# The long down projection as seven quarter products, its weight sums made by GpSimd during the long attention, and raw weights for the short MLP

### Which function is being tuned?

```python
D_MODEL = 1024; D_FF = 3 * D_MODEL

def encoder_layer(x, ...):
    proj = x @ w_in + b_in
    ...                                  # RG-LRU branch and banded attention branch, gated and merged
    x = layer_norm(ALPHA * x + mix, ln1_g, ln1_b)
    hu = depthwise_conv(x @ w_up + b_up, w_ffn_conv, b_ffn_conv, FFN_CONV_PAD)
    val, gt = jnp.split(hu, 2, axis=-1)
    ffn = (jax.nn.gelu(gt) * val) @ w_down + b_down      # (S, 3072) @ (3072, 1024)
    return layer_norm(ALPHA * x + ffn, ln2_g, ln2_b)
```

### What was edited?

The hidden matrix A and the down weights B are cut in four quarters each, and the product is made of seven products of 12 steps: 84 steps of 12 matmuls. Sums of quarters of A (S1 to S4) are made by VectorE in SBUF during the down projection; sums of quarters of B (T1 to T4) are made by GpSimd in 24 pieces during the long attention and go through DRAM (`t_dram`). The products alternate between banks 0 to 3 and 4 to 7; some pairs accumulate in a bank, and VectorE adds each bank's result into `acc_down`. The first four steps are split inside the last period of the up projection. GpSimd no longer splits the value halves during the long down projection, and nothing of the down weights is saved split. The short MLP reads the raw down weights and the raw value halves and GpSimd splits them there, in place in the second half of each weight buffer. The diff, cut:

```diff
...
-STEPS = 2 * FT
+HALF_FT = FT // 2
+PRODUCTS = ("A11.B11", "A12.B21", "S2.T2", "S1.T1", "S3.T3", "S4.B22", "A22.T4")
+BANKS_OF = (0, 4, 0, 4, 0, 4, 0)
+FRESH = ("A11.B11", "A12.B21", "S1.T1")
+TILEWISE = ("A22.T4",)
+STEPS = HALF_FT * len(PRODUCTS)
 RING = 4
+RAWS = 5
 LAST_K = 2
+
+
+def first_step(name):
+
+    return HALF_FT * PRODUCTS.index(name)
+
+
+def product_of(s):
+
+    return PRODUCTS[s // HALF_FT]
+
+
+def drained(name, t):
+
+    return 4 * PRODUCTS.index(name) + t + 1
+
+
+CHUNK = 4
+S_AT = {}
+for _j in range(HALF_FT // 2):
+    S_AT[18 + 2 * _j], S_AT[19 + 2 * _j] = ("S1", _j), ("S2", _j)
+    S_AT[40 + 2 * _j], S_AT[51 + 2 * _j] = ("S3", _j), ("S4", _j)
+S_ADDS = [S_AT[_s] for _s in sorted(S_AT)]
+X_LOADS = 65
+X_HEADS = 75
+MEANS = 76
+T_COLS = 256
+T_GROUPS = HALF_FT * CH // T_COLS
+T_FIRST = 4
...
+        kept_at = {"A21": [at_w + 8192 * c for c in range(3)],
+                   "A12": [at_x + 8192 * c for c in range(3)],
+                   "A11": [at_x + 24 * 1024 + 8192 * c for c in range(3)],
+                   "A22": [at_x + 56 * 1024, at_h + 32 * 1024, at_h + 40 * 1024]}
...
+        S_HOME = {"S1": "A21", "S2": "A11", "S3": "A21", "S4": "A12"}
...
-                two_at_a_time("attn", A["w_qkv_mix"], D_MODEL, D_MODEL)
-                two_at_a_time("y_lru", A["w_lru"], SLAB, D_MODEL, lambda: load_y(0, T))
+                def load_quarters(j):
+
+                    k, c = j // 2, T_COLS * (j % 2)
+                    if j:
+                        t_stored.need(sp, 64 * j)
+                    for n, rows, at in (("B12", k, CH), ("B11", k, 0), ("B22", k + HALF_FT, CH), ("B21", k + HALF_FT, 0)):
+                        sp.dma_start(t_quarter[n][:, :], A["w_down"][rows, :, at + c:at + c + T_COLS]).then_inc(t_in.sem, 16)
+
+                def store_sums(j):
+
+                    t_made.need(sp, j + 1)
+                    for n, home in (("T1", "B12"), ("T2", "B22"), ("T3", "B11"), ("T4", "B21")):
+                        sp.dma_start(t_dram[n][j // 2, :, T_COLS * (j % 2):T_COLS * (j % 2 + 1)], t_quarter[home][:, :]).then_inc(t_stored.sem, 16)
+
+                s0 = first_slab(0, "attn")
+                for n in range(SLABS["attn"]):
+                    load(s0 + n, n % 2, A["w_qkv_mix"][n, :, :])
+                    save(s0 + n - 2, n % 2)
+                    if n < 2 and order_lru[s0 + n - 2][0] == "gates":
+                        sp.dma_start(gs_dram[blk, :, :], gs[:, :].bitcast(F32)).then_inc(gs_saved, 16)
+                    j = n - T_FIRST
+                    if j == 0:
+                        sp.wait_ge(phase_end, 3 * end_of(0, "lru"))
+                        sp.wait_ge(gs_saved, 16 * BLOCKS)
+                    if j > 0:
+                        store_sums(j - 1)
+                    if j >= 0:
+                        load_quarters(j)
...
+                def load_w(s):
+
+                    if s >= RAWS:
+                        sp.wait_ge(step_split, 2 * (s - RAWS) + 2)
+                    sp.dma_start(w_raw[s % RAWS][:, :], w_source(product_of(s).split(".")[1], s % HALF_FT)).then_inc(raw_landed[s % RAWS].sem, 16)
...
+                def fetch_mlp(free, g, n):
+
+                    slot, slab = SLOT[n], FIRST["mlp"] + 12 * g + n
+                    if n >= 2 * FG:
+                        sp.wait_ge(slab_done, free)
+                        sp.dma_start(short_raw[slot][:, :], A["w_down"][FG * g + n - 2 * FG, :, :]).then_inc(w_landed[slot], 16)
+                    elif n % 2:
+                        fetch(free, slab, slot)
+                    else:
+                        sp.wait_ge(slab_done, free)
+                        sp.dma_start(slabs[1][slot][:, :, CH:D_MODEL].bitcast(F32), w_split[slab, :, :, CH:D_MODEL]).then_inc(w_landed[slot], 16)
+                        sp.dma_start(short_raw[slot][:, 0:CH], A["w_up"][2 * FG * g + n, :, 0:CH]).then_inc(value_landed[n // 2].sem, 16)
...
+                    def sum_quarters(j):
+
+                        b11, b12, b21, b22 = (t_quarter[n][:, :] for n in ("B11", "B12", "B21", "B22"))
+                        t_in.need(pool, 64 * j + 64)
+                        order(pool.tensor_tensor(b12, b12, b11, ALU.subtract))
+                        order(pool.tensor_tensor(b22, b22, b12, ALU.subtract))
+                        order(pool.tensor_tensor(b11, b22, b11, ALU.subtract))
+                        pool.tensor_tensor(b21, b21, b22, ALU.subtract).then_inc(t_made.sem, 1)
+
+                    s0 = first_slab(q, "attn")
+                    for n in range(SLABS["attn"]):
+                        split(s0 + n, n % 2, landed(s0, n // 2, n % 2), D_MODEL,
+                              use(0, "attn", n) - 1).then_inc(split_done, 1)
+                        pool.wait_ge(split_done, s0 + n + 3)
+                        if n > T_FIRST:
+                            sum_quarters(n - T_FIRST - 1)
+                    sum_quarters(T_GROUPS - 1)
...
-                    for i in range(FAST):
-                        k = i % 2
-                        pool.wait_ge(rest_in[k][0], REST_BASE + 16 * (i // 2 + 1))
-                        if i == 1:
-                            pool.wait_ge(form_used, 7 * FAST)
-                            pool.wait_ge(form_saved[1][0], FORM_BASE + 24 * FAST)
-                        if i >= 2:
-                            pool.wait_ge(rest_saved[k][0], SAVED_BASE + 16 * (i // 2))
-                        pool.sem_inc(begun, 1)
-                        order(pool.tensor_scalar(rest[k][:, 0, :], rest_raw[k][:, :], 1.0, 1.0, ALU.mult, ALU.mult))
-                        pool.tensor_tensor(rest[k][:, 1, :], rest_raw[k][:, :], rest[k][:, 0, :].bitcast(F32),
-                                           ALU.subtract).then_inc(rest_split, 1)
...
+                def split_short(slot, width):
+
+                    head = slabs[1][slot][:, 0, 0:width]
+                    pool.sem_inc(begun, 1)
+                    order(pool.tensor_scalar(head, short_raw[slot][:, 0:width], 1.0, 1.0, ALU.mult, ALU.mult))
+                    pool.tensor_tensor(slabs[1][slot][:, 1, 0:width], short_raw[slot][:, 0:width], head.bitcast(F32),
+                                       ALU.subtract).then_inc(short_split, 1)
+
+                with order.loop(NG, 2 * FG) as g:
+                    for n in range(0, 2 * FG, 2):
+                        value_landed[n // 2].need(pool, 16 * g + 16)
+                        split_short(SLOT[n], CH)
+                    for kk in range(FG):
+                        pool.wait_ge(w_landed[DOWN_SLOT[kk]], 16 * use(1, "mlp", 2 * FG + kk, g))
+                        split_short(DOWN_SLOT[kk], D_MODEL)
...
-                        def down_tile(tt, slot, kk):
-
-                            first = down_bank(tt)
+                        def down_tile(s, t):
+
+                            name, k, slot = product_of(s), s % HALF_FT, s % RING
                             for n, (wl, xl) in enumerate(((0, 0), (0, 1), (1, 0))):
-                                for f in range(2):
-                                    last = nc.tensor.matmul(ps[:, first + f, :], H_down[slot][:, xl, (tt % 4) * P:(tt % 4 + 1) * P],
-                                                            W_down[slot][:, wl, f * CH:(f + 1) * CH],
-                                                            start=(kk == 0 and n == 0), stop=(kk == FT - 1 and n == 2))
+                                last = nc.tensor.matmul(ps[:, BANKS_OF[PRODUCTS.index(name)] + t, :],
+                                                        H_down[slot][:, xl, t * P:(t + 1) * P], w_slot(s)[:, wl, :],
+                                                        start=(name in FRESH and k == 0 and n == 0),
+                                                        stop=(k == HALF_FT - 1 and n == 2), skip_group_check=True)
                             return last
...
+                        for name in PRODUCTS:
+                            at = first_step(name)
+                            whole = HALF_FT - (LAST_K if name in TILEWISE else 0)
+                            for k in range(whole):
+                                pe.wait_ge(step_split, 2 * (at + k) + 2)
+                                for t in range(4):
+                                    if k == 0:
+                                        bank_free(name, t)
+                                    last = down_tile(at + k, t)
                                 last.then_inc(step_used, 1)
...
                     def split_step(s):
 
-                        k, slot = s % 2, s % RING
+                        slot = s % RING
                         dve.wait_ge(down_rounded, 2 * s + 1)
-                        order(V.tensor_tensor(W_down[slot][:, 1, :], raw[k][:, 0:D_MODEL], W_down[slot][:, 0, :].bitcast(F32), ALU.subtract))
+                        V.tensor_tensor(w_slot(s)[:, 1, :], w_raw[s % RAWS][:, :], w_slot(s)[:, 0, :].bitcast(F32),
```

(188 more changed lines are left out.)

319 lines of the change are left out of this document (138 added, 181 removed).

### Where does the old version spend its time?

The page is one execution under the profiler, slowest core; times in us unless marked ns, Lnnn a source line. Parts: engine busy times, 40 slices in busy tenths (PEclk is TensorE's granted clock), DMA queues, the critical chain, the costliest instruction groups (busy, mean ns, idle before and its releaser), DMA issues.

```text
span 2675.3 us, 32667 instructions
## 1 busy us (share of the span) xinstructions
PE 2601.6 (97%) x11634; PEld 2144.6 (80%) x11634; DVE 1629.2 (61%) x2037; ACT 958.3 (36%) x1346; POOL 573.8 (21%) x306
## 2 busy tenths in 40 slices
PE   8998999999999999899999999999999999999998
PEld 6887888888778878788888888877788777888886
DVE  6899756435703649888888576467642325644445
ACT  3676713213400015444444333358732312111112
POOL 3554532232133522323232022300000000000000
PEclk9999999999999999999999999999999999999999
DMA  5665644544686843444444799976656793555544
GB/s 215 206 197 169 205 177 146 184 158 164 234 344 223 301 170 148 151 179 155 175 158 171 269 384 335 354 244 222 222 189 221 258 355 142 193 193 193 194 190 159
DMA packets 199872, 571.81 MB, mean 214 GB/s; under 512 B 16167, under 2 KB 43047, under 8 KB 197712
## 3 DMA queue, kind: packets, MB, share of 16 engines
q1 hardware_dynamic: 143712, 469.75, 48.7%
q10 hardware_dynamic: 56048, 100.59, 10.6%
HBM read 338.25 MB, written 223.10 MB: 210 GB/s over the span
## 4 chain that ended last, share of the span: by engine, by line
PE 77%; DVE 10%; DMA 7%; ACT 3%; issue 1%; ACTq 0%; SPq 0%; POOL 0%; DVEq 0%; POOLq 0%
PE ps L1182 33%; PE ps L1587 14%; PE ps L1363 8%; PE ps L1537 5%; PE ps L1457 5%; PE ps L1649 4%; DMA gate_in<-gate_dram 3%; PE ps L1226 2%; DMA raw<-w_down 2%; PE ps L1346 2%; PE ps L1396 1%; PE ps L1383 1%; DVE tau L2450 1%; DMA W<-w_split 1%; PE ps L1233 1%
## 5 line engine op out<-in xcount | busy, mean ns | idle before, releaser
L1182 PE MATMUL ps<-XH,W 128*128 128x512 f32 x2752 | 811.8, 393 | 25.6 <-POOL W L1041 10.3
L1182 PEld LDWEIGHTS ps<-XH,W 128*128 128x128 f32 x2752 | 519.4, 189 | 143.7 <-issue 11.9
L1182 PE MATMUL ps<-XL,W 128*128 128x512 f32 x1376 | 483.9, 391 | 0.0
L1182 PEld LDWEIGHTS ps<-XL,W 128*128 128x128 f32 x1376 | 260.2, 189 | 54.1
L1649 PE MATMUL ps<-Wd,Hd 128*128 128x512 f32 x1152 | 262.7, 390 | 2.1 <-DVE Hd L2919 2.0
L1649 PEld LDWEIGHTS ps<-Wd,Hd 128*128 128x128 f32 x1152 | 215.7, 188 | 48.9 <-DVE Hd L2919 3.3
L1363 PE MATMUL ps<-XH,W 128*128 128x512 f32 x672 | 216.4, 393 | 0.0
L1040 POOL TENSOR_SCALAR W<-raw 128x1024 fp32r<-128x1024 f32 (+2 forms) x72 | 88.5, 1230 | 564.1 <-PE ps L1182 295.7
L1041 POOL TENSOR_TENSOR W<-raw,W 128x1024 fp32r<-128x1024 f32 (+2 forms) x72 | 203.4, 2825 | 6.0
L1128 POOL TENSOR_TENSOR A<-raw,A 128x512 fp32r<-128x512 f32 x66 | 127.6, 1934 | 308.9 <-ACT A L2144 302.4
L1587 PE MATMUL ps<-XH,A 128*128 128x512 f32 x528 | 170.1, 390 | 0.0
(11 more groups left out here) (304 smaller groups left out, 4661.3 us busy)
## 6 DMA issues: line engine op xcount, KB each, us to landing
W<-w_split SPq DMA_DIRECT2D x130, 1024.0 KB, 6.8
w_split<-W SPq DMA_DIRECT2D x59, 1024.0 KB, 6.2
w_split<-A SPq DMA_DIRECT2D x66, 512.0 KB, 3.8
raw<-w_up SPq DMA_DIRECT2D x48, 512.0 KB, 5.7
raw<-w_down SPq DMA_DIRECT2D x48, 512.0 KB, 6.4
w_split<-Wd SPq DMA_DIRECT2D x24, 1024.0 KB, 8.4
raw<-w_qkv_mix SPq DMA_DIRECT2D x28, 512.0 KB, 4.0
h_dram<-l_h SPq DMA_DIRECT2D x24, 512.0 KB, 3.8
```

The costliest lines, as they stand in the source:

```text
L1182: last = nc.tensor.matmul(bank(group, c), lhs(wl, k), rhs(xl, k, c), start=(k == 0 and n == 0), stop=(k == nk - 1 and n == 2))
```

### How fast was the old version?

| what | value |
|---|---|
| time, median of 3 runs | 2669.34 us |
| span of the profiled execution | 2675.3 us |
| TensorE busy | 2601.6 us (97%) |
| VectorE busy | 1629.2 us (61%) |
| ScalarE busy | 958.3 us (36%) |
| GpSimd busy | 573.8 us (21%) |
| matmuls of the long down projection (L1649) | 1152, 262.7 us busy, from 1489.2 to 1753.6 us |
| its 16 DMA queues' busy share, 1530 to 1760 us | 0.96, 357 GB/s |
| VectorE and ScalarE busy, 1530 to 1760 us | 140.6 and 80.2 of 230 us |

### What was predicted before the run?

The prediction took TensorE to bound the kernel where the change acts, in the long down projection. It summed 2669.3 - 32.8 + 10 (attention loop) + 5 (VectorE's pace and tail) + 1 (short MLP) = 2652 us, range 2637 to 2668.

### Faster or slower?

Slower: a run takes 5.1% more time than it did.

The kernel with the change takes 2805.88 us (median of 4 runs, 2802.38 to 2810.18) against 2669.49 us before (median of 4 runs, one more than above); the ratio is 1.0512, 95% interval 1.0497 to 1.0527. It is slower by 136 us; the forecast was 2652 us, within 2637 to 2668.

What follows compares the result with a forecast made beforehand.

Steps and rivals of the forecast that it cites:

- The saving in the down projection: Long down projection: 144 of 1152 matmuls go, at 0.228 us each, saving 32.8 us, all on the path.
- VectorE's pace: Long down projection: VectorE has to keep up with 2.74 us steps; a ring of four steps absorbs most; 2 us charged.
- The loop in the attention: Long attention: SyncE's wait for GpSimd's sums between two slab loads makes a loop of one slab, some 14 us.
- their lead: Long attention, projection slabs: 10 us or more of lead, taken off the loss of about 3 us a slab.
- my 10 us: Long attention: seven slabs of second projections and two of the first lose about 3 us each, less lead: 10 us.
- The strongest way to the other side: Long attention: loop of 18 us or more, loads queued behind stores and quarters; some 70 us lost, about 2712 us.
- all slower outcomes together: Whole kernel: chance 0.08 of being slower, against 0.82 for faster by over 0.2% and 0.10 for within 0.2%.
- The short MLP: 1 us forecast: Short MLP: about 28 us of GpSimd splits fit in each group of 66 us of TensorE; 1 us lost.
- The transition to the short LRU: Before the short LRU, after the long down projection: a longer VectorE tail, charged 3 us.

### Why was the prediction wrong?

**The cause of the measured outcome.** In the long attention SyncE waits for GpSimd's sums of the weight quarters between two loads of attention weights, and GpSimd makes the sums that it waits for only after it has split the slab just loaded. Load, split, sums, stores, quarter loads and the next load stand in one closed loop of 20.3 us per slab, where the slabs before came every 13.9 us on average. Over 22 turns that is 141 us, and the up projection starts 147 us later. With GpSimd's sums moved ahead by one slab, everything else the same, the kernel took 2670.4 us in the place of 2805.9 us; with the sums left out and plain quarters read in their place 2659.3 us. So the order of the work, and not its amount, made the kernel slower: the sums themselves cost about 11 us, which is what the rest of the change gained.

**The saving in the down projection: right in kind, a part of it was lost.** 1152 matmuls became 1008, and 144 at 0.228 us are 32.8 us. The stage went from 264.4 to 239.6 us, 24.8 us less; I had allowed 2 us for VectorE's pace, and 8 us went. VectorE was not the limit: a 128x512 subtraction of the hidden tile took 0.68 us there, less than the 0.80 us assumed, and it was busy 190 of 240 us. TensorE waits 7.0 us in this stage. Of these 4.9 us lie at the start, which I had not seen: ten 1 MB loads of hidden quarters fill the DMA queues from 1645 to 1690 us, the 256 KB weight loads beside them take 12.7 us to land, ScalarE waits 26.5 us for them before it can round them, and VectorE and then TensorE wait behind it. The other 2.1 us are one wait near the end, beside the first final normalisations on VectorE. DMA issues of the kernel after in that stretch:

```profile
h_A<-h_dram SPq DMA_DIRECT2D x10, 1024.0 KB, 14.0
w_raw<-w_down SPq DMA_DIRECT2D x15, 256.0 KB, 12.7
```

**The loop in the attention: the mechanism was named, its size was wrong.** This is the step that failed. The prediction had SyncE wait for the sums between two loads and saw that this closes a loop of one slab, but gave that loop 14 us: split 3.9, sums 2.9, stores landing and issues 3, load 4.0. Measured in one turn: split 3.5, sums 3.2, stores 3.2, quarter loads 1.8, then 8.1 until the next split. Two terms were missed. The issue alone of eight small DMAs holds SyncE 3.6 us, so that stores and quarters take 5.0 and not 3. And the split of slab n + 1 does not wait for its own load alone, but also for the store of slab n - 1, 1 MB out of the same weight buffer; SyncE issues that store behind the load, so it was held back by the same wait. It lands 7.6 us after its issue, and the load beside it 5.5 us and not 4.0. With the store issued one slab earlier the kernel took 2753.1 us, 53 us less (one run). With three of GpSimd's four sums left out it took 2762.8 us, 43 us less (one run), though GpSimd is idle for 15 us around each split: the sums count because they stand in the loop.

**What 14 or 20 us mean.** Below the 16.5 us at which the attention's own slabs come, a loop costs only in the projection slabs and uses up their lead first; that gave my 10 us. (Nine slabs at 3 us, less 10 us of lead, are 17 us and not 10; against 147 us this slip is small.) Above 16.5 us it costs in every slab and no lead helps. The strongest way to the other side that the prediction named, a loop of 18 us or more and 2712 us, was the right one, but all slower outcomes together had a chance of 0.08, far too low, and even it reckoned too little: 70 us, from 18 us a turn over 21 slabs, where 22 turns of 20.3 us cost 141.

**The wait holds the whole queue.** "DMA: Bandwidth & Descriptors" of the Trainium skill, in its section "Anatomy of one DMA — SWDGE (gpsimd) path", says that DMA engines do not wait on semaphores, but that the issuing sequencer waits before it dispatches. The trace agrees, here for SyncE's own DMAs: SyncE waited 315.2 us for GpSimd's last sum between 400 and 860 us, and the slab load and the slab store that stood behind this wait had no part in the sums. That the sequencer is held is what turned one wait into a loop.

**The clock.** The granted clock was 0.78 from 600 to 700 us, TensorE spending part of that time at 1.2 in the place of 2.4 GHz, after it had been idle for gaps in each turn. It is a consequence: with the loop opened the same stretch has 1.00.

**The short MLP: 1 us forecast, about 9 us measured.** GpSimd's splits fit, as forecast, but they slow VectorE. From the first to the last matmul with the heads of the hidden tile in the short down projection the stretch is 352.6 us before and 361.6 us in the kernel with the sums one slab earlier. The same VectorE operations before, then in that kernel (columns: busy, mean ns of one | idle before):

```profile
L2724 DVE SCALAR_TENSOR_TENSOR g_conv<-g_raw,cols,g_conv 128x512 f32<-128x512 f32 x21 | 15.8, 752 | 2.5
...
L2733 DVE TENSOR_TENSOR HL<-v_conv,HH 128x512 fp32r<-128x512 f32 x21 | 14.5, 693 | 0.7
...
L2720 DVE TENSOR_SCALAR g_conv<-g_raw,cols 128x512 f32<-128x512 f32 x21 | 11.5, 548 | 57.7 <-ACT g_raw L2299 57.6
```

```profile
L2870 DVE SCALAR_TENSOR_TENSOR g_conv<-g_raw,cols,g_conv 128x512 f32<-128x512 f32 x22 | 28.2, 1280 | 2.5
L2866 DVE TENSOR_SCALAR g_conv<-g_raw,cols 128x512 f32<-128x512 f32 x21 | 27.4, 1307 | 41.3 <-ACT g_raw L2433 41.3
...
L2879 DVE TENSOR_TENSOR HL<-v_conv,HH 128x512 fp32r<-128x512 f32 x22 | 17.1, 777 | 0.8
...
L1670 PE MATMUL ps<-W,HH 128*128 128x512 f32 x384 | 106.0, 394 | 5.9 <-DVE HL L2879 4.1 <-POOL W L1283 1.8
```

VectorE's busy time in that stretch goes from 157 to 223 us, and TensorE waits 4.1 us for the hidden tile that VectorE makes and 1.8 us for the split weights, the longest of these waits near the start and near the end of the stretch. "GPSIMD Engine Reference" of the Trainium skill, in the table of its section "1. Specifications", states that the SBUF interfaces are shared with VectorE, in contention with VectorE instructions in a 2-port perf mode or with two SBUF inputs. The trace agrees only in part: `scalar_tensor_tensor`, with two such inputs, took 1280 ns in the place of 752 beside GpSimd, but the subtraction of the hidden tile, also with two, only 777 in the place of 693, while `tensor_scalar`, with one, went from 548 to 1307. The mode in which an operation ran is not in these rows. That this slowing is the cause of all 9 us was read from the traces and not isolated by a run.

**The transition to the short LRU** was charged 3 us for a longer VectorE tail. In the first 106 us behind the last down matmul TensorE is idle for 3.4 us before and for 4.2 us with the sums one slab earlier, so the traces show about 1 us. The whole way from there to the last matmul of the short output projection is 508.3 us before and 502.9 us with the sums one slab earlier, but the profiled execution of the kernel before is about 8 us longer than its usual ones, and the excess may lie here: these two figures do not settle whether the 3 us were lost.

### What carries over to other kernels?

When work is added behind an existing in-order queue of DMA issues, list everything that stands behind the new wait, stores that free buffers as much as loads, and follow the circle until it closes: if what is waited for needs something that is issued behind the wait, the sum of all latencies becomes the period. Compare this period with each rhythm of the stage, not with the average; here it exceeded the slowest one, 16.5 us, and cost in every turn. Having the awaited work done one turn earlier needed only another order of GpSimd's work, with no further buffer, and was worth 135 us here.

### What did the runs show of the hardware that was not expected?

Four loads or stores of 128 KB held SyncE's queue for about 1.8 us, 0.44 us each, no less than the 0.43 us of one load of 512 KB: what a DMA costs the queue that issues it hardly fell with its size. At the start of the down projection, with the DMA queues full, a 256 KB load took 12.7 us to land. Beside GpSimd's splits some 128x512 VectorE operations took far longer on average, `scalar_tensor_tensor` 1280 ns in the place of 752 and `tensor_scalar` 1307 in the place of 548, while a plain subtraction of two tiles hardly changed, 777 in the place of 693.
